# One group of prompt tokens becomes two: groups of 128, 256 and 192 tokens in a transformer block with gathered experts

**Trace summary.** The page is one execution under the profiler, slowest core; times in us unless marked ns, Lnnn a source line. Parts: engine busy times, 40 slices in busy tenths (PEclk is TensorE's granted clock), DMA queues, the critical chain, the costliest instruction groups (busy, mean ns, idle before and its releaser), DMA issues. The chain is left out here.

```text
span 2917.0 us, 31474 instructions
## 1 busy us (share of the span) xinstructions
PE 2102.7 (72%) x10991; PEld 1334.7 (46%) x10991; DVE 1498.3 (51%) x3579; ACT 612.9 (21%) x1798; POOL 1499.4 (51%) x1509
## 2 busy tenths in 40 slices
PE   8999988985967889967789956755177776654054
PEld 6788854774645567633355633322144442111010
DVE  4421033056989975246630478777766665006800
ACT  4331036022433220024520112311011110000000
POOL 1210000024445576646654678777756776557765
PEclk9999989987978999978999977776588987877566
DMA  5224352544863999988889979989989999999998
GB/s 184 87 77 142 132 205 99 178 160 157 276 220 108 323 385 382 385 314 312 288 341 381 355 240 380 407 314 354 380 318 363 375 392 356 401 385 367 357 375 306
DMA packets 209779, 843.31 MB, mean 289 GB/s; under 512 B 25752, under 2 KB 32728, under 8 KB 190104
## 3 DMA queue, kind: packets, MB, share of 16 engines
q0 software_dynamic: 170912, 644.95, 59.6%
q1 hardware_dynamic: 38712, 196.36, 18.3%
HBM read 821.80 MB, written 23.54 MB: 290 GB/s over the span
## 5 line engine op out<-in xcount | busy, mean ns | idle before, releaser
L3322 POOL DMA_INDIRECT e_ring<-in_peer_u,e_idx x576 | 672.5, 1168 | 422.3 <-DVE e_dot L3478 233.5
L3322 POOL DMA_INDIRECT e_ring<-in_peer_v,e_idxT x576 | 609.1, 1058 | 338.2 <-issue 159.4
L3478 DVE CUSTOM_DVE_ANT_0 e_ring<-e_ring,e_h 128x1024 f32<-128x1024 f32 x576 | 706.6, 1261 | 115.8 <-DMA e_ring<-in_peer_u,e_idx 54.3
L3389 PE MATMUL ps<-e_ring,e_wz 128*32 128x512 f32 x2304 | 365.5, 761 | 336.5 <-DMA e_ring<-in_peer_v,e_idxT 308.6
L3389 PEld LDWEIGHTS ps<-e_ring,e_wz 128*32 128x32 f32 x2304 | 76.8, 127 | 547.2 <-issue 537.5
L362 PE MATMUL ps<-hTb,wb 128*128 128x320 f32 x384 | 111.9, 447 | 0.0
L1685 POOL CAST ra_atf<-ra_at 128x32 f32<-128x32 uint32 x8 | 1.7, 213 | 173.8 <-DVE ra_hit L1678 173.8
L362 PEld LDWEIGHTS ps<-hTb,wb 128*128 128x128 f32 x384 | 73.8, 197 | 29.5 <-issue 3.8
L3521 DVE TENSOR_TENSOR e_x<-e_x,ps 128x512 f32<-128x512 f32 x10 | 6.4, 684 | 154.0 <-PE ps L3389 154.0
L1084 POOL MEMSET inda<- 128x256 f32 x1 | 0.3, 312 | 150.7 <-POOLq L3771 150.7
L641 POOL TENSOR_TENSOR sa_xdt<-xnata,dt 128x512 f32<-128x512 f32 x8 | 8.3, 1044 | 114.3 <-ACT mTa L504 97.1
(11 more groups left out here) (728 smaller groups left out, 4333.3 us busy)
## 6 DMA issues: line engine op xcount, KB each, us to landing
wb<-in_weights SPq DMA_DIRECT2D x63, 1024.0 KB, 4.9
e_ring<-in_weights SPq DMA_DIRECT2D x36, 1024.0 KB, 4.9
wb<-in_late_weights SPq DMA_DIRECT2D x6, 2048.0 KB, 10.5
room<-in_late_weights SPq DMA_DIRECT2D x6, 2048.0 KB
h<-in_weights SPq DMA_DIRECT2D x11, 1024.0 KB
xs<-in_weights SPq DMA_DIRECT2D x10, 1024.0 KB
e_ring<-in_peer_u,e_idx POOLq DMA_INDIRECT x576
e_ring<-in_peer_v,e_idxT POOLq DMA_INDIRECT x576
```

The costliest lines, as they stand in the source:

```text
L3322: nc.gpsimd.indirect_dma_start(out=self.ring[:, self.slot(place), :], out_offset=None, in_=k.peer_u if kind == "u" else k.peer_v, in_offse ...
L3389: last = nc.tensor.matmul(k.ps[32 * b:32 * b + 32, self.SUMS + i, :], self.wz[:, at:at + 32], self.ring[:, self.slot(self.v_at[n]), 512 * ...
L3478: v.tensor_tensor_reduce(uu, uu, self.h[:, tile % 2, :], 1.0, 0.0, ALU.mult, ALU.add, self.dot[:, tile % 2, t:t + 1]).then_inc(self.dotted, 1)
```

**Starting point.**

| | before |
|---|---|
| median of 3 runs | 2913.44 us |
| the profiled execution, its own time | 2918.7 us |
| its span in the trace | 2917.0 us |
| TensorE / VectorE / ScalarE / GpSimd busy | 72% / 51% / 21% / 51% |
| moved by DMA | 843.31 MB, mean 289 GB/s |
| share of the expert gathers' queue (q0) of 16 engines | 59.6% |

**Reference program.**

```python
h = rmsnorm(x); z, xbc, dt, q, kv, gates = split(h @ w_in)
x = x + (g1 * (mamba(z, xbc, dt) @ w_ssm_branch) + g2 * (attend(q, kv) @ w_attn_branch)) @ w_out
def _peer(h, peer_wq, peer_sub_keys, peer_u, peer_v):
    ...
    experts = jnp.take_along_axis(cand_i, best_pos, axis=-1)
    g = jax.nn.softmax(best_s, axis=-1)
    act = jax.nn.gelu(jnp.einsum('nd,nhkd->nhk', h, peer_u[experts]).astype(jnp.float32))
    return jnp.einsum('nhk,nhkd->nd', (g * act).astype(peer_v.dtype), peer_v[experts])
```

**Change tried.** The dense stages run in three groups instead of two: `a` with tile 0 (128 tokens), `b` with tiles 1 and 2 (256), `c` with tile 3 and the samples (192 columns). Each group reads all projection weights again. The order of the gathers is laid anew: 16 empty places follow tile 0's u rows; half of tile 0's v rows (64) stand by themselves in group `b`, the other half stand among tile 1's u rows in group `c`. Group `b` works off 208 places, `c` 448, the samples' stages 356; 156 gathers are left for the end, as many as before. Only tile 2's experts are named between dots; tile 1's are named in group `b`'s query stage. The pages of the compressed cache, gathered in `a`'s attention, go two steps to a hook. The weights have 5, 3 and 4 slots in the three groups.

```diff
--- before.py
+++ after.py
...
@@ -1080,7 +1081,7 @@
             own = Link(pool, pool_s)
             for n in range(len(jobs)):
                 ex.pool(n)
-                if n == 4:
+                if n == min(4, len(jobs) - 1):
                     own(gp.memset(k.ind[:], 1.0 / CMP))
                     own(gp.affine_select(out=k.ind[:], in_=k.ind[:], compare_op=ALU.is_ge, fill=0.0, base=P * t0,
                                          pattern=[[P, TP], [0, AH], [-CMP, N]], channel_multiplier=1))
...
@@ -1378,9 +1379,10 @@
         W = P * (g.prompt[-1] + 1)
         duos = [(t, br, 2 * j2 + jj) for t in g.prompt for j2 in range(HPK // 2) for br in (1, 2) for jj in range(2)]
         N = len(duos)
-        homes = [k.xs] if g.first else [k.xs, k.h]
-        rest = k.zs[:, D_INNER // 2:]
-        in_rest = D_INNER // 2 // W
+        per = D_INNER // (2 * W) * 2
+        homes = [k.xs] if g.first else [k.xs, k.h] if g.sample else [k.xs, k.zs]
...
@@ -1416,7 +1418,8 @@
             for i in range(N):
                 ex.pool(i)
                 if g.first:
-                    pages.pool(i)
+                    for step in (2 * i, 2 * i + 1):
+                        pages.pool(step)
 
         @block.tensor
         def _(pe):
...
...
...
@@ -1584,9 +1590,11 @@
             sp.dma_start(row[:], k.norm_ffn_w.partition_broadcast(P)[:, 0, :]).then_inc(row_in, 16)
             k.w.feed(sp)
             if g.first:
-                for i, t in enumerate((2, 3)):
-                    sp.dma_start(k.x_ahead[i], k.x_prompt[0, P * t:P * t + P, :]).then_inc(k.ahead_in[i], 16)
-                sp.dma_start(k.x_ahead[2][0:NS, :], k.x_sample.rearrange("b s d -> (b s) d")).then_inc(k.ahead_in[2], 16)
+                for t in (1, 2):
+                    sp.dma_start(k.x_ahead[t - 1], k.x_prompt[0, P * t:P * t + P, :]).then_inc(k.ahead_in[t - 1], 16)
+            elif not g.sample:
+                sp.dma_start(k.x_ahead[2], k.x_prompt[0, P * 3:P * 3 + P, :]).then_inc(k.ahead_in[2], 16)
+                sp.dma_start(k.x_ahead[3][0:NS, :], k.x_sample.rearrange("b s d -> (b s) d")).then_inc(k.ahead_in[3], 16)
             for i, t in enumerate(g.prompt):
                 sp.wait_ge(added, i + 1)
                 sp.dma_start(k.x1_dram[P * t:P * t + P], x[:, i]).then_inc(x_out, 16)
...
@@ -1727,9 +1736,11 @@
             sp.dma_start(skT[:], k.keys_turned).then_inc(sk_in, 16)
             for i in range(HC):
                 k.w.feed(sp, i // 2 + k.w.slots)
-                store(i)
-            for i in range(NS_BUF):
-                sp.wait_ge(s_out[i], 16 * (HC // NS_BUF))
+                if TP == 2:
+                    store(i)
+            if TP == 2:
+                for i in range(NS_BUF):
+                    sp.wait_ge(s_out[i], 16 * (HC // NS_BUF))
 
         @block.gpsimd
         def _(pool):
@@ -1788,7 +1799,8 @@
             def copy_s(i):
                 act.wait_ge(scored, i + 1)
                 if i >= NS_BUF:
-                    act.wait_ge(s_out[i % NS_BUF], 16 * (i // NS_BUF))
+                    if TP == 2:
+                        act.wait_ge(s_out[i % NS_BUF], 16 * (i // NS_BUF))
                     act.wait_ge(ranked, (i - NS_BUF) // 2 + 1)
                 a.copy(s[:, i % NS_BUF], k.ps[:, 2 + i % 2, 0:NP].rearrange("p (t n) -> p t n", t=TP)).then_inc(s_copied, 1)
 
...
@@ -3110,12 +3122,14 @@
 
     NR = 14
     FILL = 16
-    indexed = [0, 2, S]
+    PAUSE = 16
+    indexed = [0, 1, 3, S]
 
     def __init__(self, nc, k, ctx, looped):
         self.nc, self.k, self.looped = nc, k, looped
-        before = [k.share[n] for n in ("norm", "conv", "ssd", "zgate", "bs", "kv", "qk", "cmp_prompt")]
-        self.spread = sum(before), sum(before) + k.share["attn_prompt"]
+        before = sum(k.shares["b"].values()) + sum(
+            k.shares["c"][n] for n in ("norm", "conv", "ssd", "zgate", "bs", "kv", "qk", "cmp_prompt"))
+        self.spread = before, before + k.shares["c"]["attn_prompt"]
         sb = lambda n, s, d=F32: ctx.enter_context(nc.sbuf_tensor("e_" + n, s, d))
         sem = lambda n: ctx.enter_context(nc.semaphore("e_" + n))
         self.ring = sb("ring", [P, self.NR, D])
@@ -3168,14 +3182,14 @@
 
         LAG, LATE = 28, 64
         u(0, 0, P)
+        order.extend([("none", 0)] * self.PAUSE)
+        v(0, 0, P - LATE)
         u(1, 0, LAG)
-        both(1, LAG, P, 0, 0)
-        v(0, P - LAG, P)
-        v(1, 0, P - LATE)
+        both(1, LAG, LAG + LATE, 0, P - LATE)
+        u(1, LAG + LATE, P)
         u(2, 0, LAG)
-        both(2, LAG, min(P, LAG + LATE), 1, P - LATE)
-        u(2, min(P, LAG + LATE), P)
-        v(1, P - max(0, LAG + LATE - P), P)
+        both(2, LAG, P, 1, 0)
+        v(1, P - LAG, P)
         u(3, 0, LAG)
         both(3, LAG, P, 2, 0)
         v(2, P - LAG, P)
@@ -3183,7 +3197,9 @@
         u(S, 0, NS)
         v(3, P - LAG, P)
         v(S, 0, NS)
-        assert len(order) == 2 * T
+        self.real = [p for p, (kind, n) in enumerate(order) if kind != "none"]
+        self.seq = {p: i for i, p in enumerate(self.real)}
+        assert len(self.real) == 2 * T
         self.order = order
         self.u_at = {n: p for p, (kind, n) in enumerate(order) if kind == "u"}
         self.v_at = {n: p for p, (kind, n) in enumerate(order) if kind == "v"}
@@ -3200,7 +3216,7 @@
             put("dve", last + 2, lambda t=t: self.weigh(t))
             put("pe", last + 3, lambda t=t: self.turn(t))
             put("act", last + 4, lambda t=t: self.stage_v(t))
-            assert self.v_at[P * t] > last + self.NR + 8
+            assert self.v_at[P * t] > last + (self.NR + 8 if t else 12)
             if t + 1 in self.looped:
                 for h in range(PH):
                     put("pool", self.u_at[P * t + (10 + h if h < 2 else 10 + 9 * h)],
@@ -3231,9 +3247,9 @@
         for p, (kind, n) in enumerate(order):
             if kind == "u":
                 put("dve", p + self.later.get(p, 0), lambda n=n: self.dot_u(n))
-            elif n % 4 == 0:
+            elif kind == "v" and n % 4 == 0:
                 put("pe", p, lambda n=n: self.sum_v(n // 4))
-        self.steps, self.end = steps, 2 * T + 32
+        self.steps, self.end = steps, len(order) + 32
 
 
 
@@ -3259,7 +3275,11 @@
 
     def slot(self, place):
 
-        return (place + 6) % self.NR
+        return (self.seq[place] + 6) % self.NR
+
+    def landed(self, place):
+
+        return self.ring_in[self.slot(place)], 16 * (self.seq[place] // self.NR + 1)
 
     def go(self, name, until):
         for place in range(self.at[name], until):
@@ -3294,11 +3314,13 @@
 
     def gather_until(self, passed):
 
-        while self.gathered < min(2 * T, max(self.limit(), self.ahead)):
-            before = self.gathered - self.NR
-            if before >= 0 and self.freed(before) >= passed:
+        while self.gathered < 2 * T and self.real[self.gathered] < max(self.limit(), self.ahead):
+            place, before = self.real[self.gathered], self.gathered - self.NR
+            if before >= 0 and self.freed(self.real[before]) >= passed:
                 break
-            self.gather(self.gathered)
+            if place == self.v_at[0] and passed <= self.u_at[P - 1] + 5:
+                break
+            self.gather(place)
             self.gathered += 1
 
     def gather(self, place):
...
@@ -3627,13 +3649,14 @@
     def __init__(self, nc, k, ctx):
         self.k = k
         self.sems = {g: [ctx.enter_context(nc.semaphore(f"w{g}_in{i}")) for i in range(n)]
-                     for g, n in (("a", 5), ("b", 4))}
+                     for g, n in (("a", 5), ("b", 3), ("c", 4))}
 
     def start(self, g):
         k = self.k
         ring = k.ex.ring[:].rearrange("p r n -> p (r n)")
         self.places = [k.wb[:, i, :] for i in range(2)]
-        self.places += [ring[:, 2 * D * i:2 * D * i + 2 * D] for i in range(3)] if g.first else [k.h[:], k.xs[:]]
+        self.places += [ring[:, 2 * D * i:2 * D * i + 2 * D] for i in range(3)] if g.first else [k.h[:], k.xs[:]] if g.sample else [
+            k.xs[:]]
         self.slots, self.sem = len(self.places), self.sems[g.name]
         self.pieces = []
         self.list_pieces()
@@ -3647,7 +3670,7 @@
         parts = [1 + CONV_DIM // 256, D_INNER // 256, KD // 2 * 3 + 4 + HPK // 2 + 1, KD // 2 * 2 + KD // 2 + PH]
         assert sum(parts) == len(self.pieces)
         self.part = [part for part, n in enumerate(parts) for _ in range(n)]
-        free = [[0, 1], [0, 1, 2], [0, 1, 2, 3], [0, 1, 2, 3]]
+        free = [[0, 1], [0, 1, 2], [0, 1, 2, 3], [0, 1, 2, 3]] if g.sample else [[0, 1]] + [[0, 1, 2]] * 3
         opens = {2: [0, 1, 1, 3], 3: [0, 1, 2, 3]}
         last, total = [-1] * self.slots, [0] * self.slots
         self.slot, self.before, self.counts, self.opens = [], [], [], []
@@ -3710,12 +3733,12 @@
 def build(nc, k):
     with ExitStack() as ctx:
         allocate(nc, k, ctx)
-        first, second = Group("a", [0, 1]), Group("b", [2, 3, 4])
```

(81 more changed lines are left out.)

**Estimate beforehand.** The prediction took TensorE to pace the dense first and second groups and DMA bytes to set the end from 1000 us on. 465 + 720 + 860 + 695 + 237 = 2977, stated as 2960 us, range 2850 to 3060.

**After the run.** Slower: a run takes 5.2% more time than it did.

| | before | after |
|---|---|---|
| median | 2917.34 us (10 runs) | 3069.1 us (10 runs, 3058.79 to 3080.49) |
| ratio to before | | 1.0517, 95% interval 1.0487 to 1.0548 |
| span of the profiled execution | 2917.0 us | 3072.9 us |
| TensorE busy | 2102.7 us | 2153.5 us |
| moved by DMA | 843.31 MB | 906.33 MB |

What follows compares the result with a forecast made beforehand.

Steps and rivals of the forecast that it cites:

- the bytes set the end: From 1000 us to the end, DMA share 0.91 to 0.96 at 342 to 366 GB/s, the bytes moved set the end.
- the added weight read costs 173 us there: Third read of the projection weights, about 63 MB at 0.365, costs about 173 us where the DMA engines are full.
- these two terms: Third group 860 us at about 355 GB/s instead of 1030; samples' stages about 695 us instead of 965.
- 270 were forecast: Samples' stages: 356 gathers instead of 548, 101 MB less at 366 GB/s, so 965 us becomes about 695.
- 465 were forecast: First group, now 128 tokens: about 465 us instead of 685.
- the 290 allowed: First group's 60 weight pieces at 128 columns: falling from 416 us to about 290.
- the 120 and 65 us allowed for it: First group's remainder: the other 204 us fall to about 120, since page work stays; 65 us of routing stay.
- 720 were forecast: Second group, 256 tokens: 416 us of pieces, three key tiles, own routing, 208 gathers beside it; about 720 us, new time.
- 860 were forecast: Third group: 448 gathers and the same weights, 305 MB, fewer columns; 860 us at about 355 GB/s instead of 1030.
- forecast at 237 us: The end: its 156 rows stay at 237 us.
- the sum by stages (2977): Whole kernel: 465 + 720 + 860 + 695 + 237 = 2977 us.
- The 17 us then taken off for overlap in the second group: Second group: some routing and waits should overlap better than allowed, so 2960 us was said instead of 2977.

**Why the prediction had the direction right and the size wrong.**

**The main cause of the 5.2%.** The third dense pass adds a group of 256 tokens that takes 770 us, in which TensorE is busy for 664 us, and beside which only the first tile's expert rows can be used: 192 gathers (the 208 places that the prediction called gathers hold 16 empty ones). Leaving out 53 MB of that group's weights changed nothing (3069.5 against 3069.1 us); leaving out half of the matmuls of its weight products, with every byte still moved, took 193 us off TensorE's busy time there and 103 us off the kernel (2966.3 us). So its bytes do not set its pace, and TensorE sets it for at least part of the way. What the pass returns is less than it costs: the first group ends 267 us earlier, the last dense group is 137 us shorter with fewer columns, the samples' stages 195 us shorter with those 192 gathers fewer, the end 15 us. That leaves 156 us.

**Why the last group returned only 137 us.** It still carries 448 gathers, and with 192 columns instead of 320 it is no longer TensorE that paces it. The longest wait of TensorE in that group after the change, and the one that answers to it in the group of before (line waited for, us in all, times, longest):

```profile
PE ps L3411 <- DMA e_ring<-in_peer_v,e_idxT: 137.2, 26, 15.9
```

```profile
PE ps L3389 <- DMA e_ring<-in_peer_v,e_idxT: 12.6, 1, 12.6
```

Both lines are the sums of v rows that wait for a gathered row. Before, the 448 gathers hid under a group in which TensorE was busy for 845 of 1032 us; now it is busy for 581 of 895 and waits for them. Moving 64 of the gathers from this group to the samples' stages took 75 us off one and put 70 on the other, so a gather has nearly one price in both, 1.1 to 1.2 us; beside the second group's TensorE work it cost about 0.3 us (64 v rows more made that group 18 us longer). The work that could hide gathers was moved ahead of the point at which their indices are known.

**The step that failed: that from 1000 us to the end the bytes set the end, and that the added weight read costs 173 us there.** The prediction took a DMA share of 0.91 to 0.96 and 342 to 366 GB/s for full engines, and priced the third group and the samples' stages by their bytes; these two terms came out 92 us short together. With 52 MB of weights left out in its last group, about 36 of them in the 715 us that ran at a share of 0.91 (342 GB/s fell to 292), the kernel before kept its time (ratio 1.0003, 0.9973 to 1.0032). In the changed kernel the same cut in the third group saved about 30 us (1.0517 to 1.0416), and the cut in the second group nothing. That 173 us lies near the measured 152 us is luck. What the runs showed in its place is a price by gathers and not by bytes: 64 gathers fewer in the third group, 34 MB, made it 62 to 75 us shorter, where 52 MB of weights gave about 30.

Even where the rate was highest, the weights' bytes cost little. The first line is the middle of the third group. The second and third lines run between the same two matmuls, the first of the gate's projection and the transpose of the compressed branch's scores, in the changed kernel and with 52 MB of the third group's weights left out:

```profile
core 0: us, PE busy (x) PEld busy (x) DVE busy (x) ACT busy (x) POOL busy (x), PEclk, DMA share, GB/s
1420.00:1670.00 250.00, 178.52 (x1115) 148.72 (x1114) 158.84 (x363) 36.93 (x125) 173.01 (x156) 0.86 1.02 408
1405.00:1677.00 272.00, 189.34 (x1164) 158.86 (x1162) 175.24 (x401) 41.21 (x141) 189.98 (x172) 0.85 1.02 403
1398.00:1661.00 263.00, 194.87 (x1164) 162.54 (x1162) 175.43 (x401) 40.75 (x140) 187.06 (x171) 0.86 0.93 331
```

The rate of 408 GB/s is clearly above the 366 that the prediction took for the limit, and with the rate down from 403 to 331 GB/s the stretch was 9 us shorter; the rest of the 30 us came before and behind it. The Trainium skill, "Perfetto Trace Analysis", § Identifying the Most-Contended Engine, says that occupancy misleads for the 16 DMA engines and that the HBM bandwidth used is to be read instead. The runs agree with the first half, since a DMA share of 0.91 over 715 us did not make 36 MB cost time; the bandwidth used, 342 GB/s there, would have misled in the same way.

**The samples' stages: 195 us gained where 270 were forecast.** The forecast divided 101 MB by 366 GB/s, 1.43 us a gather. The stage gave back 195 us for 192 gathers, 1.0 us each, and its rate fell from 366 to 334 GB/s: part of it seems to be set by its own chains, which no run tested. In its longest stretch TensorE is busy for 222 of 284 us at a DMA share of 0.83:

```profile
2390.00:2674.00 284.00, 222.18 (x1628) 137.72 (x1628) 150.97 (x296) 53.74 (x89) 140.22 (x135) 0.87 0.83 299
```

**The first group: 418 us where 465 were forecast.** A piece takes 3.6 us at 128 columns, where 4.8 was assumed from the busy time of small 128-column matmuls in another stage. At that pace 60 pieces are about 215 us, an estimate from three loads, instead of the 290 allowed; what is left, some 200 us, is more than the 120 and 65 us allowed for it. (The forecast's own terms, 290, 120 and 65, add up to 475, not 465.) The pace of a weight pass is read from the spacing of the weight loads; it gave 6.9 us at 256 columns and 3.6 at 128, so TensorE's projection time goes with the columns. The 576 columns are the same in two groups and in three, and TensorE's busy time rose by 51 us only.

**The second group: 770 us where 720 were forecast.** At the same 256 columns the old first group took 685. Of the 85 us more, the sums of 64 v rows keep TensorE busy for 33 us (first figure behind the length of the stretch); how the rest divides between longer attention rows, fewer weight slots and the gathers beside it was not separated.

```profile
418.00:1188.00 770.00, 33.02 (x256) 6.96 (x256) 1.04 (x5) 0.00 (x0) 0.91 0.63 227
```

**The third group, 895 us where 860 were forecast,** was priced by bytes, 305 MB at 355 GB/s. The rows of before give 316 MB for the old second group (315 us at 227 GB/s and 715 at 342), which would make 890; that this comes near is luck, since with 52 MB less the group still took 865 us, at 298 GB/s. About 30 us go with its weight bytes; its pace goes with the gathers. The end was forecast at 237 us and took 238, but the forecast cut the old kernel at 2680 us; by the marks used here, at 2664, the old end took 253 and the old samples' stages 947, so the samples' stages returned 75 us less than forecast and the end 15 more. The misses add up to -47 + 50 + 35 + 57 + 1 = 96 us, the distance of the sum by stages (2977) from the span (3073). The forecast of a slower kernel held because the second group's TensorE time was counted nearly in full; the reason given beside it, the bytes, was not the one. The 17 us then taken off for overlap in the second group went the wrong way.

**The order of the v rows.** With all 128 v rows of the first tile in the second group the kernel took 3039.4 us, ratio 1.0411 (1.0371 to 1.0451): holding half of them back costs about one of the 5.2 percentage points.

**What stays open.** Leaving out half of the matmuls of the second group's weight products took 193 us off TensorE's busy time there and 103 off the group; which chain holds the other 90 was not tried. Nor was it separated what sets the price of a gather outside the second group: its issue, its landing, or the ring of 14 slots. In the third group GpSimd, which issues the gathers, itself waited 119 us for VectorE's dots to free slots, and a longer ring was not tried:

```profile
POOL e_ring L3344 <- DVE e_dot L3500: 118.9, 37, 10.5
```

**What to carry to other kernels.**

Splitting work into more groups to start a stream of transfers earlier pays only if enough of the stream can stand beside the added pass: here 192 gathers, worth about 1 us each where they were taken away, stood against 366 us more in the dense groups (418 + 770 + 895 against 685 + 1032). Before bytes are put into a sum, ask of each stage whether fewer bytes would shorten it; here, two stages in which TensorE was busy for 84 and 86% of the time did not get shorter with fewer bytes, at DMA shares of 0.91 and 0.63. Price a moved transfer by what the stage gives back for it, not by its size over the mean rate.

**What the runs showed of the hardware that was not expected.**

DMA held 408 GB/s over 250 us of the third group, with indirect gathers and weight loads side by side. The Trainium skill, "DMA: Bandwidth & Descriptors", § Where 436 GB/s comes from, gives about 358 GB/s per core as what binds between HBM and SBUF and 435 GB/s as the fabric's ceiling. With one core at work the trace lies between the two, so the lower figure did not bind here.

A DMA share near 1 was no sign of a limit: between 1000 and 1715 us the kernel before moved 342 GB/s at a share of 0.91, and with weights left out 292 GB/s at 0.82 in the same 715 us.
